# Layer norms shifted by the mean of six of eight tiles, with a second spread row and the affine on ScalarE

### What does this kernel compute?

```python
def layer_norm(x, g, bias):
    xf = x.astype(jnp.float32)
    mu = jnp.mean(xf, axis=-1, keepdims=True)
    var = jnp.mean(jnp.square(xf - mu), axis=-1, keepdims=True)
    return ((xf - mu) * lax.rsqrt(var + LN_EPS) * g + bias).astype(x.dtype)

def hybrid_layer(x, w_in, conv_w, ..., w_out, ln_g, ln_b):
    ...
    out = jnp.einsum("ble,ed->bld", jnp.concatenate([attn, ssm], axis=-1), w_out)
    return layer_norm(DEEPNORM_ALPHA * x + out, ln_g, ln_b)
```

### What does the change do?

The shift is the mean of the first six tiles (it is summed and spread between the products of tiles 6 and 7). Those six tiles are centred by it while tile 7's product runs; the last two are scaled and shifted ahead of their product and then get it added. The variance is that of the shifted tiles, less the square of the rest of the mean, which small matmuls total from the last two tiles. The rest, times the inverse root, is spread as a second row in PSUM and subtracted. Gain and bias move from VectorE to ScalarE, the copies of both spread rows fall away, and SyncE issues the stores.

```diff
@@ -204,6 +204,10 @@
         if u >= RING:
             e.wait_ge(*s["unit_split"](u - RING))
         e.dma_start(m.RAW[:, u % RING, :], m.ins["ws"][u]).then_inc(*s[f"raw{u % RING}"].add(u))
+    for k in range(KD):
+        e.wait_ge(*s["copied"]("ln", 1, k))
+        e.dma_start(m.out[:, k, :], m.X[:, k, :]).then_inc(*s["stored"].add(k))
+    e.wait_ge(*s["stored"](KD - 1))
 
 
 def gpsimd_program(e, m, s):
@@ -312,6 +316,38 @@
             w = mm(psum[6][:, q * P:(q + 1) * P], m.ST[:, c + q:c + q + 1].to_broadcast([P, P]), m.IDENT, q == 0, True)
         w.then_inc(*s["spread"].add(key))
         emptied[6] = s["updated"]("x", key, KD - 1) if key in ("out", "memout", "down") else s["rstd"](key)
+
+    def shifted_total(L, k):
+
+        e.wait_ge(*s["updated"]("z", L, k))
+        first = k == KD - 2
+        if first:
+            free(6)
+        for q in range(NT):
+            w = mm(psum[6][:, q:q + 1], m.X[:, k, q * P:(q + 1) * P], m.ONEC, first and q == 0, not first)
+        if first:
+            e.wait_ge(*s["summed"](("ln", L), k))
+            free(7)
+            src = m.SUMS
+        else:
+            w.then_inc(*s["total"].add("rest", L))
+            emptied[6] = s["step"](("ln", L), "rest")
+            e.wait_ge(*s["squared"](("ln", L), k))
+            src = m.SQ[:, k % 2, :]
+        for q in range(NT):
+            w = mm(psum[7][:, q:q + 1], src[:, q * P:(q + 1) * P], m.ONEC, first and q == 0, not first)
+        if not first:
+            w.then_inc(*s["total"].add(("ln", L)))
+            emptied[7] = s["step"](("ln", L), "v")
+
+    def shifted_spread(L):
+        for b, c, made in ((6, 44, "root"), (7, 60, "offset")):
+            e.wait_ge(*s["step"](("ln", L), made))
+            free(b)
+            for q in range(NT):
+                w = mm(psum[b][:, q * P:(q + 1) * P], m.ST[:, c + q:c + q + 1].to_broadcast([P, P]), m.IDENT, q == 0, True)
+            w.then_inc(*s["spread"].add(("ln", L), b))
+            emptied[b] = s["step"]("offset", L, KD - 1)
 
 
     e.wait_ge(*s["con"]())
@@ -742,16 +778,21 @@
         two_tiles(range(3, KD))
         spread(("ssm", L, 1), 0)
         two_tiles(range(KD, 2 * KD))
-        for j in range(2, KD):
+        for j in range(2, KD - 1):
             dense(O_hi, O_lo, 2 * KD, ("z", L, j), "updated")
-        e.wait_ge(*s["summed"]("z", L, KD - 2))
+        e.wait_ge(*s["summed"]("z", L, KD - 3))
         free(6)
-        mm(psum[6][:, :], m.CON[:, C_ONE:C_ONE + P], m.SUMS[:, :], True, False)
-        e.wait_ge(*s["updated"]("z", L, KD - 1))
-        mm(psum[6][:, :], m.CON[:, C_ONE:C_ONE + P], m.X[:, KD - 1, :], False, True).then_inc(*s["total"].add("mean", L))
-        emptied[6] = s["rstd"]("mean", L)
-        total(("ln", L))
-        spread(("ln", L), 1)
+        mm(psum[6][:, :], m.CON[:, C_ONE:C_ONE + P], m.SUMS[:, :], True, True).then_inc(*s["total"].add("shift", L))
+        emptied[6] = s["rstd"]("shift", L)
+        key = ("z", L, KD - 1)
+        b = m.bank[key] = next_bank()
+        free(b)
+        product(psum[b][:, :], O_hi, O_lo, 2 * KD, key, ks=range(2 * KD - 4), more=True)
+        shifted_total(L, KD - 2)
+        product(psum[b][:, :], O_hi, O_lo, 2 * KD, key, ks=range(2 * KD - 4, 2 * KD))
+        emptied[b] = s["updated"](*key)
+        shifted_total(L, KD - 1)
+        shifted_spread(L)
         place["tile"] += place["tile"] % 2
     return place["block"] // BLOCKS
 
@@ -1152,21 +1193,24 @@
         rstd(("ssm", L, 1), 0)
         for k in range(KD + 4, 2 * KD):
             out_hi(k)
-        feed(m.unit["z", L, KD - 1] + 3)
-        e.wait_ge(*s["total"]("mean", L))
-        copy(m.RSTD[:, 0, :], m.psum[6][:, :], "rstd", "mean", L, scale=1.0 / D)
+        last = m.unit["z", L, KD - 3]
+        feed(last + 3)
+        e.wait_ge(*s["total"]("shift", L))
+        copy(m.RSTD[:, 0, :], m.psum[6][:, :], "rstd", "shift", L, scale=1.0 / ((KD - 2) * P))
+        feed(last + 4)
         for k in range(KD):
-            e.wait_ge(*s["step"]("centred", L, k))
+            e.wait_ge(*s["updated"]("z", L, k) if k > KD - 3 else s["step"]("centred", L, k))
             square(("ln", L), k, m.X[:, k, :])
-        rstd(("ln", L), 1)
+            if k in (1, 5, 6):
+                feed(last + {1: 5, 5: 6, 6: 7}[k])
         for k in range(KD):
-            e.wait_ge(*s["updated"]("x", ("ln", L), k))
+            e.wait_ge(*s["step"]("offset", L, k))
+            e.activation(m.X[:, k, :], m.X[:, k, :], ACT.Identity, scale=m.LP[:, L_LNG + k:L_LNG + k + 1],
+                         bias=m.LP[:, L_LNB + k:L_LNB + k + 1]).then_inc(*s["copied"].add("ln", L, k))
             if L == 0:
+                e.wait_ge(*s["copied"]("ln", L, k))
                 copy(m.AH[:, k, :], m.X[:, k, :], "hi", "layer", 1, k)
                 feed_group(m.unit["z", 0, KD - 1] + 1, k)
-            else:
-                e.dma_start(m.out[:, k, :], m.X[:, k, :]).then_inc(*s["stored"].add(k))
-    e.wait_ge(*s["stored"](KD - 1))
 
 
 def vector_program(e, m, s, n_units):
@@ -1218,6 +1262,9 @@
         e.wait_ge(*s["total"](key))
         e.tensor_scalar(v, m.psum[7][:, 0:nt], scale, eps, ALU.mult, ALU.add).then_inc(*step(key, "v"))
         after(key, "v")
+        root(key, v, r, t, u)
+
+    def root(key, v, r, t, u):
         e.tensor_scalar(r.bitcast(I32), v.bitcast(I32), -0.5, 1597463007.0, ALU.mult, ALU.add).then_inc(
             *step(key, "guess"))
         after(key, "guess")
@@ -1839,32 +1886,62 @@
         for k in range(4, KD):
             gain(k, 0)
             out_lo(KD + k)
-        for j in range(KD):
+        for j in range(KD - 2):
             if j > 1:
                 feed(m.unit["z", L, j] + 3)
             else:
                 feed(m.unit["z", L, 0] + 3 + j)
             e.wait_ge(*s["tile"]("z", L, j))
             stt(m.X[:, j, :], m.X[:, j, :], ALPHA, bank("z", L, j), ALU.mult, ALU.add).then_inc(*s["updated"].add("z", L, j))
-            if 0 < j < KD - 1:
+            if j:
                 e.wait_ge(*s["updated"]("z", L, j))
                 if j > 1:
                     e.wait_ge(*s["summed"]("z", L, j - 1))
                 e.tensor_tensor(m.SUMS[:, :], m.X[:, 0, :] if j == 1 else m.SUMS[:, :], m.X[:, j, :], ALU.add).then_inc(
                     *s["summed"].add("z", L, j))
-        e.wait_ge(*s["rstd"]("mean", L))
-        for j in range(KD):
+
+        last = m.unit["z", L, KD - 3]
+        e.wait_ge(*s["rstd"]("shift", L))
+        for j in (KD - 2, KD - 1):
+            stt(m.X[:, j, :], m.X[:, j, :], ALPHA, R0, ALU.mult, ALU.subtract).then_inc(*step("short", L, j))
+        feed(last + 4)
+        for j in range(KD - 2):
             e.tensor_tensor(m.X[:, j, :], m.X[:, j, :], R0, ALU.subtract).then_inc(*step("centred", L, j))
             if j > 1:
                 add_square(("ln", L), j - 1)
-        inverse_root(("ln", L), 1, EPS2)
-        e.wait_ge(*s["rstd"](("ln", L)))
+        feed(last + 5)
+        for j in (KD - 2, KD - 1):
+            e.wait_ge(*s["tile"]("z", L, j))
+            after("short", L, j)
+            e.tensor_tensor(m.X[:, j, :], m.X[:, j, :], bank("z", L, j), ALU.add).then_inc(*s["updated"].add("z", L, j))
+            if j == KD - 2:
+                add_square(("ln", L), j - 1)
+                feed(last + 6)
+                add_square(("ln", L), j)
+                feed(last + 7)
+        key = ("ln", L)
+        v, r, t, u, d, dr = (ST[:, c:c + NT] for c in (32, 44, 40, 52, 56, 60))
+        e.wait_ge(*s["total"]("rest", L))
+        e.tensor_scalar(d, m.psum[6][:, 0:NT], 1.0 / D, None, ALU.mult, ALU.bypass).then_inc(*step(key, "rest"))
+        after(key, "rest")
+        e.tensor_tensor(t, d, d, ALU.mult).then_inc(*step(key, "rest squared"))
+        after(key, "rest squared")
+        e.tensor_scalar(t, t, -EPS2, None, ALU.add, ALU.bypass).then_inc(*step(key, "less eps"))
+        e.wait_ge(*s["total"](key))
+        after(key, "less eps")
+        stt(v, m.psum[7][:, 0:NT], 1.0 / D, t, ALU.mult, ALU.subtract).then_inc(*step(key, "v"))
+        after(key, "v")
+        root(key, v, r, t, u)
+        after(key, "root")
+        e.tensor_tensor(dr, d, r, ALU.mult).then_inc(*step(key, "offset"))
+        e.wait_ge(*s["spread"](key, 6))
         for j in range(KD):
             x = m.X[:, j, :]
-            e.tensor_tensor(x, x, R1, ALU.mult).then_inc(*step("even", L, j))
+            e.tensor_tensor(x, x, m.psum[6][:, :], ALU.mult).then_inc(*step("even", L, j))
             after("even", L, j)
-            e.tensor_scalar(x, x, LP[:, L_LNG + j:L_LNG + j + 1], LP[:, L_LNB + j:L_LNB + j + 1], ALU.mult,
-                            ALU.add).then_inc(*s["updated"].add("x", ("ln", L), j))
+            if j == 0:
+                e.wait_ge(*s["spread"](key, 7))
+            e.tensor_tensor(x, x, m.psum[7][:, :], ALU.subtract).then_inc(*step("offset", L, j))
             if L == 0:
                 low(m.AL[:, j, :], x, m.AH[:, j, :], "layer", 1, j)
```

### Where does the old version spend its time?

The page is one execution under the profiler, slowest core; times in us unless marked ns, Lnnn a source line. Parts: engine busy times, 40 slices in busy tenths (PEclk is TensorE's granted clock), DMA queues, the critical chain, the costliest instruction groups (busy, mean ns, idle before and its releaser), DMA issues.

```text
span 1791.0 us, 21255 instructions
## 1 busy us (share of the span) xinstructions
PE 1660.4 (93%) x8400; PEld 1341.3 (75%) x8400; DVE 1085.5 (61%) x1775; ACT 700.5 (39%) x1324; POOL 15.7 (1%) x23
## 2 busy tenths in 40 slices
PE   7898898999889999999989899999979999999994
PEld 6566566878767888888868688887767778888783
DVE  4689754355758555542267577756447857775634
ACT  4322332244444232232234266644223446664411
POOL 0000000000000000000000000000000000000000
PEclk9889999999999999999999899999989999999997
DMA  5312112232211322232322223222211232222211
GB/s 207 106 47 82 60 35 71 100 112 95 82 59 59 104 96 95 94 118 106 106 70 95 71 73 82 83 72 94 93 60 60 103 87 72 71 81 75 94 48 47
DMA packets 43827, 150.66 MB, mean 84 GB/s; under 512 B 4912, under 2 KB 7088, under 8 KB 43600
## 3 DMA queue, kind: packets, MB, share of 16 engines
q1 hardware_dynamic: 36288, 132.14, 21.2%
q0 software_dynamic: 2368, 8.46, 2.2%
q10 hardware_dynamic: 5072, 8.71, 1.4%
HBM read 145.55 MB, written 3.74 MB: 83 GB/s over the span
## 4 chain that ended last, share of the span: by engine, by line
PE 79%; DVE 15%; ACT 4%; issue 2%; ACTq 0%; DMA 0%; DVEq 0%
PE bank L246 22%; PE bank L249 22%; PE bank L251 21%; PE bank L290 11%; PE bank L294 3%; DVE WL L1181 3%; DVE SC L1316 2%; DVE T L1314 1%; ACT WH L768 1%; DVE XS L1195 1%; DVE ACV L1195 1%; DVE SUMS L1213 1%; ACT PR L878 0%; ACT AH L775 0%; DVE OL L1195 0%
## 5 line engine op out<-in xcount | busy, mean ns | idle before, releaser
L246 PE MATMUL bank<-AH,WH 128*128 128x512 f32 (+1 forms) x1368 | 554.0, 405 | 40.6 <-DVE WL L1181 17.1
L249 PE MATMUL bank<-AH,WL 128*128 128x512 f32 (+1 forms) x1368 | 539.9, 395 | 0.0
L251 PE MATMUL bank<-AL,WH 128*128 128x512 f32 (+1 forms) x1368 | 515.6, 394 | 0.0
L1181 DVE TENSOR_TENSOR WL<-RAW,WH 128x1024 fp32r<-128x1024 f32 x252 | 306.7, 1219 | 188.0 <-ACT WH L768 187.9
L246 PEld LDWEIGHTS bank<-AH,WH 128*128 128x128 f32 (+1 forms) x1368 | 259.9, 190 | 108.2 <-ACT AH L775 16.0
L768 ACT ACTIVATE WH<-RAW 128x1024 fp32r<-128x1024 f32 x252 | 263.9, 1051 | 183.7 <-PE bank L246 183.5
L249 PEld LDWEIGHTS bank<-AH,WL 128*128 128x128 f32 (+1 forms) x1368 | 260.2, 190 | 57.4 <-issue 3.4
L251 PEld LDWEIGHTS bank<-AL,WH 128*128 128x128 f32 (+1 forms) x1368 | 258.5, 189 | 57.7
L246 PE MATMUL bank<-OH,WH 128*128 128x512 f32 x256 | 101.1, 395 | 8.3 <-DVE TCV L1195 3.8
L249 PE MATMUL bank<-OH,WL 128*128 128x512 f32 x256 | 99.7, 390 | 0.0
L251 PE MATMUL bank<-OL,WH 128*128 128x512 f32 x256 | 94.4, 389 | 0.0
(11 more groups left out here) (258 smaller groups left out, 2129.0 us busy)
## 6 DMA issues: line engine op xcount, KB each, us to landing
RAW<-ws_dram SPq DMA_DIRECT2D x252, 512.0 KB, 3.2
A<-decay_rows POOLq DMA_DIRECT2D x16, 512.0 KB, 5.7
X<-x_dram ACTq DMA_DIRECT2D x8, 256.0 KB, 10.0
out_dram<-X ACTq DMA_DIRECT2D x8, 256.0 KB, 2.1
bias_rows<-ROW ACTq DMA_DIRECT2D x8, 192.0 KB, 1.9
STRIP<-bias_rows ACTq DMA_DIRECT2D x1, 1024.0 KB, 5.4
memX<-mem_dram ACTq DMA_DIRECT2D x1, 1024.0 KB, 4.9
CON<-con_dram ACTq DMA_DIRECT2D x1, 680.0 KB, 8.7
```

The costliest lines, as they stand in the source:

```text
L246: w = e.matmul(o, wh, hi(k), start=k == 0, stop=False, skip_group_check=True)
L249: w = e.matmul(o, wl, hi(k), start=False, stop=False, skip_group_check=True)
L251: w = e.matmul(o, wh, lo(k), start=False, stop=k == nk - 1, skip_group_check=True)
L1181: e.tensor_tensor(m.WL[:, j, :], m.RAW[:, j, :], m.WH[:, j, :].bitcast(F32), ALU.subtract).then_inc(*s["unit_split"].add(u))
```

### What were the times without the change?

| | us |
|---|---|
| median of 3 runs (lowest, highest) | 1796.07 (1795.76, 1798.01) |
| profiled execution: time, span | 1792.5, 1791.0 |
| TensorE matmul busy | 1660.4 (93%) |
| VectorE busy | 1085.5 (61%) |
| ScalarE busy | 700.5 (39%) |
| last layer: mean copied to SBUF, start | 1761.48 |
| last layer: first tile scaled, start | 1779.22 |
| last layer: last affine, start | 1788.22 |
| first layer: mean copied to SBUF, start | 1327.89 |
| first layer: first tile scaled, start | 1345.63 |

### What was predicted before the run?

The prediction took both norms to be bound by the chain through VectorE and ScalarE behind the projection's last tile, where TensorE runs dry. Saving 4.5 us in the last layer and net zero in the first gave 1792.0 us, range 1787.0 to 1798.0.

### Faster or slower?

The edit hardly moved the run time (+0.12%).

The kernel became slower by a little: 1797.93 us against 1795.88 in the median of 20 runs each, a ratio of 1.0012 with a 95% interval of 1.0006 to 1.0017. That is 2 us, and it lies the other way than forecast. The profiled executions differ by more (spans 1799.3 and 1791.0), and most of that is not the change: up to the end of the first layer's tile 6 the work is the same in all six profiles of this study, and it took from 1311.2 to 1317.3 us. Against its own median the profiled execution of the kernel before was 3.4 us short, and that of the kernel after 2.7 us long. So the two norms are read by stretches of their own, from the end of tile 6, where the shift sum is issued (before: tile 7's issue, 10.88 us ahead of the mean sum).

A forecast was written before the change was run, and what follows sets the result against it.

The forecast's parts named there:

- The last layer saves 3 to 6, taken as 4.5: Last layer: tail from tile 6's end falls from 42.4 to near 36.5 us; 3 saved at half clock; taken 4.5.
- Scaling was to start 8.3 us earlier: Last layer: VectorE starts scaling near 22.3 us after tile 6's end, where it did at 30.6.
- the terms behind tile 7 (0.75, 2, 2 and 2.1): Last layer, after tile 7's product: update 0.75 us, totals 2, root chain 2, two spreads 2.1, no copy.
- the terms make 13.6: Last layer from first scaling: eight tiles at about 1.34 us, then ScalarE's affine 0.65 and the store 2.2.
- The first layer's net is zero, made of a start 5 to 7 us earlier and a loss of 6: First layer: scaling starts 5 to 7 us earlier, but TensorE starves behind it and loses about 6; net zero.
- a step of 3.4: First layer: each tile passes five operations one after another, about 3.4 us for 2.57; TensorE needs 2.72 a tile.
- The strongest way to a slower kernel, a half clock after the pause in tile 7, 1802 us: Tile 7's last blocks and sums take twice as long; last layer loses 1 us, first 5; slower overall had 0.15.
- The pause as a small cost: Tile 7's product: TensorE does twelve of sixteen blocks by 9.2 us, waits, sums about 2 us, ends near 16.0.

### Why was the prediction wrong?

The forecast was 1792.0 us, some 4 less than before, and the kernel took 1797.93, 2 more. **The main cause:** the change adds two waits that its savings do not cover, and in the first layer, which has both, they cost more than it saves (62.3 us from tile 6's end to the end of the next layer's first product, 56.5 before), while the last layer, which has one, still gains (39.4 for 42.5). The larger wait is TensorE's pause inside tile 7's product, in both layers: with that product in one piece the kernel took 1787.43 us, 10 less (this run and the next ones stood beside the kernel before at 1795.05 us; how much less each is goes by the ratios to it). The other is in the first layer alone: each tile passes to the next layer through scale, subtract, affine, copy and low part one after another, and VectorE stands still until ScalarE has done its two, 12.3 us in all where it was 5.6, so that the step from tile to tile is 3.55 us where it was 2.58 and TensorE's twelve matmuls a tile need 2.72. With each low part one tile later in VectorE's stream, and the same instructions, the kernel took 1791.84 us, 4 less. With both edits it took 1780.42, 16 less. With the old norm put back in the first layer alone it took 1793.15, 2 less than the kernel before, so the loss is the first layer's.

- *The last layer saves 3 to 6, taken as 4.5:* right in kind, on the low side. It saved 3.1 in the profiles (42.5 to 39.4). Scaling was to start 8.3 us earlier and started 6.0 earlier, for two reasons. Tile 7 ended 17.9 us after tile 6 and not 16.0, since its last four blocks ran mostly at the half clock, 1.2 GHz (4.6 us for 2.7). And a sum was wrong: the terms behind tile 7 (0.75, 2, 2 and 2.1) put scaling at 22.85 and not 22.3; those terms were sound, 6.85 forecast and 6.9 measured. Both spreads took 3.78 us and not 2.1, at the half clock, but scaling waited for the first alone. From first scaling to the end the terms make 13.6 and 14.6 were measured: VectorE waited 1.09 us for the second spread row.
- *The first layer's net is zero, made of a start 5 to 7 us earlier and a loss of 6:* this is the step that failed, in both terms. The start gained 2.5 (30.7 to 28.3). The three weight splits that the first layer has more, 1.22 us each in VectorE's stream, were known to the prediction, but it took only 1 to 3 us for them; the start gained 3.5 us less than in the last layer, where these splits are missing, and that is nearly their whole length. The first two stand ahead of the sums that the pause in tile 7 waits for: the pause lasted 7.3 us, in the last layer 4.1, and tile 7's product was over 20.9 us after tile 6's and not 16.0. The loss behind the start was 8.3 and not 6: the mechanism (a step of 3.4, TensorE starved) was forecast as it came, but the affine, sized at 0.65, took 0.815 us a tile, and the first tile waited 1.1 us more for the second spread row.
- *The strongest way to a slower kernel, a half clock after the pause in tile 7, 1802 us:* half of it came. The half clock was there in both layers, and the first layer lost 5.8 us where this path said 5, yet the last layer gained 3.1 where it said a loss of 1, and that its 5 came near is luck: the pause itself weighs more than its clock. The half clock added 1.6 and 1.9 us to the last blocks (4.3 and 4.6 for 2.7), where taking the pause away brought 10.
- *The pause as a small cost:* the prediction counted the pause and the sums (from 9.2 us to 16.0, less the four blocks, about 4 us) as the price of an earlier start. In the last layer it lasted 4.1 us, as counted, in the first 7.3. But it was no price that had to be paid. The sums of tile 6 were wanted by nothing ahead of tile 7's own sums; put behind tile 7's last block they left VectorE to add tile 7's product 5.3 us sooner in the first layer (15.7 us after tile 6's end, not 21.0) and 5.7 sooner in the last (12.2, not 17.9).

On the order of two engines' work, the Trainium skill, in "Perfetto Trace Analysis", section "Optimizing Scalar/DVE Operations", says that if VectorE "is saturated, offloading some work to Scalar (or even GPSIMD) may make sense". Here VectorE was not saturated, and the trace agrees with that condition as far as it goes: over the next layer's first product VectorE was busy 18.5 of 23.8 us before and 18.9 of 30.0 after, with 12.3 of idle time until ScalarE was done. The moved affine lengthened a chain and relieved no queue.

Not settled: why the next layer's first product ran partly at the half clock in the profile with the low parts moved alone (0.88 of full speed in the mean; 0.92 before the change) and not in the one with both edits (1.00) or the one with tile 7's product in one piece alone (1.00). Nor were the moved affine, the second spread row and the stores from SyncE timed one by one: from first scaling to the end the last layer grew from 11.8 to 14.6 us, of which 1.09 is the wait for that row.

### What carries over to other kernels?

Work moved to another engine in the middle of a per-tile chain adds its whole length to that chain as long as the first engine waits for the result in its own stream; here the wait went from 0.69 to 1.54 us a tile. Place the dependent operation one tile later and the first engine can work meanwhile; here the same instructions in that order took 4 us off the kernel. Before splitting a long product to slip small sums in, ask who waits for those sums: if nobody does before the product's end, the engine stands still for them. And price one change separately for each place that it is in: here the same code gained 3 us where it fed a store and lost 5 to 6 where it fed the next product.

### What did the runs show of the hardware that was not expected?

ScalarE's affine, with a scale and a bias per partition, took 0.815 us on 128 by 512 elements of SBUF, where its copy to the high part took 0.63 on the same shape.

The granted clock fell in the last layer's tile 7 though TensorE had not stood still throughout: in the 4.1 us ahead of the fall it had two idle stretches, 1.75 and 0.35 us, and otherwise sums of one column. The timeline after shows them, with the first matmul behind:

```profile
1770.89 1.05 PE L294 MATMUL bank<-CON,X 128*128 128x1 f32 x8 [1.75 <-DVE X L1916]
1772.29 1.05 PE L294 MATMUL bank<-CON,SUMS 128*128 128x1 f32 x8 [0.35 <-DVE SUMS L1257]
1773.20 0.48 PE L250 MATMUL bank<-OH,WH 128*128 128x512 f32 x1
```

From 1774.05 to 1777.04 the matmuls started 0.43 us apart, where 0.23 is usual in this kernel; the last of the product, at 1777.40, came 0.36 us behind the one before. The Trainium skill, in "TensorE: Matmul & The Clock Gate", section "Wait — 56ns, not 53.3ns?", gives 426.7 ns at the lower level and 215.7 at the higher for 512 columns; the trace agrees at the lower level (0.43 us), and has 227 ns at the higher.
